# A hybrid decoder layer on eight cores: MLP transposes by DMA, five orders in the mixer, a last tile ended by halves, masks loaded later

### What is the reference?

```python
def layer(x, c, ...):
    mod = (jax.nn.silu(c) @ w_ada + b_ada)[:, None, :]
    sh1, sc1, g1, sh2, sc2, g2 = jnp.split(mod, N_MOD, axis=-1)
    h = rmsnorm(x, norm1_g) * (1 + sc1) + sh1
    m, gla_new, conv_new = mixer(h, gla_state, conv_state, w_in, w_gate_up, b_gate, gla_norm_g, w_conv, w_out)
    x = x + g1 * m
    h = rmsnorm(x, norm2_g) * (1 + sc2) + sh2
    f = jnp.square(jax.nn.relu(h @ w_up)) @ w_down
    x = x + g2 * f
    return x, gla_new, conv_new

def mixer(h, gla_state, conv_state, w_in, w_gate_up, b_gate, gla_norm_g, w_conv, w_out):
    proj = h @ w_in                       # q, k, v, gz, r, bg, cg, hin
    ...
    o, gla_new = gla_recurrence(q, k, v, logd, gla_state)
    o = rmsnorm(o, gla_norm_g) * jax.nn.silu(r)
    u = cg * hin
    u_full = jnp.concatenate([conv_state, u], axis=1)
    yc = bg * sum(w_conv[j] * u_full[:, j:j + L] for j in range(CONV_K))
    return jnp.concatenate([o, yc], axis=-1) @ w_out, gla_new, conv_new
```

### Which lines change?

Seven things are changed. (1) From MLP tile 4 on (`DT`), the transposes of `xn` are DMA transposes, started by the SP queue, straight into `h2T`; VectorE then scales and shifts in place, and TensorE waits for that (`h2_ready`). (2) TensorE does the output projection of tile 7 ahead of tile 9's `gz`. (3) At k = 10 VectorE does the state additions `kve` 2 and 3 earlier. (4) At k = 4 it does `og` 3 before the scaling of `T` 5. (5) At k = 16 TensorE does `B` before the second MLP transpose, and VectorE `yc` before its scaling. (6) The last tile's second half of `down` comes after its first; add, square, scale and store are split by halves. (7) The identity alone and the vectors are loaded first; masks, selectors and the gate's weight only when the fourth `w_ada` part has landed. The float identity is gone.

```diff
...
+DT = NT + 4
...
-C_ID, C_EP, C_ES, C_SMT = 0, 128, 256, 384
-C_BG, C_WC, C_NG, C_GG, C_BA = 400, 402, 414, 430, 434
-NCF = 482
+C_BG, C_WC, C_NG, C_GG, C_BA, C_EP, C_ES, C_SMT = 0, 2, 14, 30, 34, 82, 210, 338
+NCF = 354
 CB_ID, CB_MP, CB_MS, CB_SP, CB_SS = 0, 128, 256, 384, 640
...
 def make_consts():
-    cf = np.zeros((128, C_BG), np.float32)
+    cf = np.zeros((128, NCF), np.float32)
     s = np.arange(128)[:, None]
     t = np.arange(128)[None, :]
-    cf[:, C_ID:C_ID + 128] = (s == t)
     cf[0, C_EP:C_EP + 128] = 1.0
...
         head, mid, end = late_outs(k)
+        if k == SPOS:
+            yield "out", head
         yield "gz", k
         yield "H", k
-        if head is not None:
+        if head is not None and k != SPOS:
             yield "out", head
...
             yield "mod", MOD_AT[k]
-        yield "T", (k + 1 if k < LAST else NT + 1)
+        if k < LAST:
+            yield "T", k + 1
         if k == SPOS + 1:
...
             yield "kvs", 7
+        if k == LAST:
+            yield "T", NT + 1
         yield "qk", k
...
             for n in norms_in(u):
-                yield "T", n
+                if n < DT:
+                    yield "T", n
         if u in SEL_IN:
...
-        ident_f = cst_f[:, C_ID:C_ID + 128]
         ident_b = cst_b[:, CB_ID:CB_ID + 128]
-        in_cst, in_cT, in_brow, in_us = sem("in_cst"), sem("in_cT"), sem("in_b_row"), sem("in_u_s")
+        in_cst, in_cst2, in_cT, in_brow, in_us = sem("in_cst"), sem("in_cst2"), sem("in_cT"), sem("in_b_row"), sem("in_u_s")
         in_ada = [sem(f"in_ada{i}") for i in range(3)]
...
         relu_done = sem("relu_done")
+        y_last, f_half = sem("y_last"), sem("f_half")
+        in_T, h2_ready, h2_scaled = [sem(f"in_T{i}") for i in range(2)], sem("h2_ready"), sem("h2_scaled")
         block = E(nc.Block())
-        CONSTS_IN = 16 * 3
+        CONSTS_IN = 16 * 2
...
+        def h2_tile(j):
+            return h2T[(j // 2) % 2][:, :, (j % 2) * 128:(j % 2 + 1) * 128]
+        def transposed(n):
+            return in_T[n % 2], 16 * len([m for m in range(DT, n + 1) if m % 2 == n % 2])
+        def h2_count(j):
+            return len([m for m in range(DT - NT, j + 1) if m != SPOS])
...
                     emptied(("bgz", 0))
+                    pe.wait_ge(in_cst2, 48)
                     pe.matmul(pb[b][:, :], lhsT=wg_sb[0:16, i * 128:(i + 1) * 128], rhs=gzb, start=True, stop=True).then_inc(full[b], 1)
...
                         for j in block_tiles(b8):
-                            emptied(("T", NT + j))
+                            if NT + j < DT:
+                                emptied(("T", NT + j))
+                            else:
+                                pe.wait_ge(h2_ready, h2_count(j))
                         if b8 == SPOS // 2:
...
                         emptied(("up", i, f))
-                    a = aT[i % 5]
-                    for t in range(len(block_tiles(b8))):
-                        for half in range(2):
-                            key = ("down", b8, t, half)
-                            b = take(key) if e == 0 else U[key][0]
-                            for kc in range(4):
-                                m = pe.matmul(pb[b][:, :], lhsT=a[:, kc * T + t * 128:kc * T + t * 128 + 128],
-                                              rhs=wdn_sb[e][:, kc, half * 512:(half + 1) * 512],
-                                              start=(e == 0 and kc == 0), stop=(e == NE - 1 and kc == 3))
-                            if e == NE - 1:
-                                m.then_inc(full[b], 1)
+                    parts = [(i, t, half) for t in range(len(block_tiles(b8))) for half in range(2)]
+                    if i == NU - 2:
+                        parts = [(i, 0, 0)]
+                    elif i == NU - 1:
+                        parts = [(i, 0, 0), (i - 1, 0, 1), (i, 0, 1)]
+                    for u, t, half in parts:
+                        e = u % NE
+                        key = ("down", b8, t, half)
+                        b = take(key) if e == 0 else U[key][0]
+                        for kc in range(4):
+                            m = pe.matmul(pb[b][:, :], lhsT=aT[u % 5][:, kc * T + t * 128:kc * T + t * 128 + 128],
+                                          rhs=wdn_sb[e][:, kc, half * 512:(half + 1) * 512],
+                                          start=(e == 0 and kc == 0), stop=(e == NE - 1 and kc == 3))
+                        if e == NE - 1:
+                            m.then_inc(full[b], 1)
...
                         act.wait_ge(xn_read, i - 1)
+                    elif i >= DT + 2:
+                        act.wait_ge(*transposed(i - 2))
                     elif i > 1:
...
                         act.wait_ge(x1_added, 2 * SPOS)
+                        act.wait_ge(in_cst2, 48)
                     if i >= 4:
...
                         act.activation(out=rl[(n - 1) % 2], in_=pb[b][:, :], func=AF.Relu).then_inc(relu_done, 1)
+                elif what == "fin" and i == LAST:
+                    x = xr[x_slot(NT + i)]
+                    act.wait_ge(fin_done, LAST - 1)
+                    act.wait_ge(y_added, 2 * LAST + 1)
+                    act.activation(out=xn[0][:, 0:512], in_=x[:, 0:512], func=AF.Square, scale=1.0 / 32, accum_out=ss[:, 0:1]).then_inc(f_sq, 1)
+                    act.wait_ge(f_sq, LAST + 1)
+                    act.activation(out=ss[:, 1:2], in_=ss[:, 0:1], func=AF.Identity, bias=eps_ap).then_inc(f_half, 1)
+                    act.wait_ge(y_last, 1)
+                    act.activation(out=xn[0][:, 512:1024], in_=x[:, 512:1024], func=AF.Square, scale=1.0 / 32, accum_out=ss[:, 2:3]).then_inc(f_sq, 1)
+                    act.wait_ge(f_sq, LAST + 2)
+                    act.wait_ge(f_half, 1)
+                    act.activation(out=ssf[:, 1:2], in_=ss[:, 2:3], func=AF.Ln, bias=ss[:, 1:2]).then_inc(f_ln, 1)
+                    act.wait_ge(f_ln, LAST + 1)
+                    act.activation(out=ssf[:, 2:3], in_=ssf[:, 1:2], func=AF.Exp, scale=-0.5).then_inc(f_rstd, 1)
                 elif what == "fin":
...
                     x = xr[x_slot(NT + i)]
-                    filled(("T", max(n for n in range(NT, min(NT + 2 * (i // 2) + 4, 2 * NT)) if n % 2 == 0)))
+                    last = max(n for n in range(NT, min(NT + 2 * (i // 2) + 4, 2 * NT)) if n % 2 == 0)
+                    if last < DT:
+                        filled(("T", last))
+                    else:
+                        act.wait_ge(*transposed(last))
                     act.wait_ge(y_added, 2 * (i + 1))
...
                     yield "kve", 1
+                    yield "kve", 2
                 if k in MOD_AT:
...
                 if k == SPOS + 1:
-                    yield "og", k - 1
-                    yield "r", k
-                    yield "kve", 2
+                    yield "kve", 3
+                if k < LAST and k != NB:
                     yield "T", k + 1
-                    yield "kve", 3
+                yield "og", k - 1
+                if k == NB:
+                    yield "T", k + 1
+                yield "r", k
+                if k == SPOS + 1:
                     yield "kve", 4
                     yield "kve", 5
-                else:
-                    yield "T", (k + 1 if k < LAST else NT + 1)
-                    yield "og", k - 1
-                    yield "r", k
+                if k == LAST:
+                    yield "yc", k
+                    yield "T", NT + 1
+                    continue
                 if end is not None:
...
                                       op0=ALU.mult).then_inc(xn_ready, 1)
+                elif what == "T" and i >= DT:
+                    dve.wait_ge(modpost, 4)
+                    for j in (8, 9):
+                        emptied(("mod", j))
+                    dve.wait_ge(*transposed(i))
+                    if i == NT + SPOS:
+                        for half in range(2):
+                            take_tmp(half)
+                            tmp_read[half] = (mod_s, 2)
+                        dve.tensor_tensor(out=by_seq(tmpG[:, :]), in0=h2_tile(SPOS).rearrange("p k (s t) -> p k s t", s=16), in1=mod_bc(2),
+                                          op=ALU.mult).then_inc(h2_scaled, 1)
+                    else:
+                        for kc in range(8):
+                            d = dve.tensor_scalar(out=h_dst(i, kc), in0=h_dst(i, kc), scalar1=modT[:, 2, kc, 0:1],
+                                                  scalar2=modT[:, 3, kc, 0:1], op0=ALU.mult, op1=ALU.add)
+                        d.then_inc(h2_ready, 1)
                 elif what == "T":
...
                     dve.wait_ge(el_ready, 1)
+                    dve.wait_ge(in_cst2, 48)
                     for q in range(4):
...
                                               in1=G[0 if j != SPOS else 1][:, half * 512:(half + 1) * 512], op=ALU.mult).then_inc(free[b], 1)
+                    if i == NBLK - 1:
```

(45 more changed lines are left out.)

### Where does the old version spend its time?

One profiled execution on the slowest core, in us unless ns is written; L12 is line 12 of the kernel. 1 busy time (PEld: TensorE's weight loads), 2 busy tenths in 40 slices (PEclk: granted clock), 3 DMA queues, 4 the chain that ended last, 5 costly groups with the idle time before them and its releaser, 6 DMA issues.

```text
span 885.6 us, 18899 instructions; the slowest of 8 cores (881.1 to 885.6 us)
## 1 busy us (share of the span) xinstructions
PE 805.1 (91%) x6867; PEld 552.2 (62%) x6966; DVE 368.8 (42%) x705; ACT 312.7 (35%) x800; POOL 238.5 (27%) x266
## 2 busy tenths in 40 slices
PE   0379979899979999999999999999999999999995
PEld 0334556577757777686666666666666666666663
DVE  0224725546464665562334253252532534425231
ACT  2245343436563554543223232232322322223121
POOL 2300336547665646642011020020200202002021
PEclk9999999999999999999999999999999999999998
DMA  8999512856422886599932002030020200201010
GB/s 191 168 183 172 100 52 72 186 196 121 97 58 74 208 156 134 143 157 189 176 81 95 1 26 72 1 96 1 5 91 1 95 2 1 95 1 48 1 47 25
DMA packets 16976, 80.19 MB, mean 91 GB/s; under 512 B 2020, under 2 KB 2804, under 8 KB 12152
## 3 DMA queue, kind: packets, MB, share of 16 engines
q0 software_dynamic: 5616, 39.36, 26.7%
q1 hardware_dynamic: 11272, 39.64, 13.6%
HBM read 96.65 MB, written 20.12 MB: 132 GB/s over the span
## 4 chain that ended last, share of the span: by engine, by line
PE 87%; DMA 4%; issue 2%; DVE 2%; ACT 2%; POOL 1%; SPq 0%; POOLq 0%; DVEq 0%; ACTq 0%
PE pb L546 55%; PE pb L741 26%; DMA wmix<-w_in_vg 2%; DMA wg_sb<-w_gate_up 2%; PE pb L592 1%; PE pb L633 1%; PE pb L575 1%; PE pb L656 0%; PE pb L702 0%; PE pb L669 0%; PE pb L671 0%; ACT late L972 0%; DVE hT L1215 0%; DVE late L1313 0%; PE pb L684 0%
## 5 line engine op out<-in xcount | busy, mean ns | idle before, releaser
L546 PE MATMUL pb<-h2T,wmix 128*128 128x256 bf16 (+3 forms) x1285 | 157.0, 280 | 6.7 <-DMA wmix<-w_in_vg 6.4
L1609 POOL TENSOR_TENSOR xr<-xr,tmpG 128x512 f32<-128x512 f32 x34 | 42.1, 1269 | 397.2 <-DVE tmpG L1373 397.2
L546 PEld LDWEIGHTS pb<-h2T,wmix 128*128 128x128 bf16 (+1 forms) x1288 | 120.6, 98 | 42.3 <-issue 9.3
L546 PE MATMUL pb<-h2T,wpre 128*128 128x256 bf16 (+1 forms) x1152 | 124.7, 267 | 0.0
L1013 ACT ACTIVATE er<-pb 128x512 f32<-128x512 f32 x68 | 40.7, 598 | 227.1 <-PE pb L546 227.1
L546 PEld LDWEIGHTS pb<-h2T,wpre 128*128 128x128 bf16 x1152 | 107.5, 98 | 18.5
L546 PE MATMUL pb<-hT,wmix 128*128 128x128 bf16 (+1 forms) x1768 | 111.5, 224 | 4.8 <-POOL hT L1507 2.8
L546 PEld LDWEIGHTS pb<-hT,wmix 128*128 128x128 bf16 (+1 forms) x1768 | 104.4, 100 | 9.0 <-issue 6.1
L1013 ACT ACTIVATE u_p<-pb 128x512 f32<-128x512 f32 x68 | 40.6, 598 | 81.6 <-PE pb L546 81.6
L1363 DVE SCALAR_TENSOR_TENSOR hT<-pb,er 128x512 bf16<-128x512 f32 x28 | 19.3, 691 | 90.0 <-ACT er L1013 90.0
L1554 POOL TENSOR_TENSOR xr<-xr,tmpG 128x512 f32<-128x512 f32 x30 | 37.8, 1266 | 70.0 <-DVE tmpG L1287 70.0
(11 more groups left out here) (202 smaller groups left out, 1149.4 us busy)
## 6 DMA issues: line engine op xcount, KB each, us to landing
wpre<-w_ada POOLq DMA_DIRECT2D x12, 1024.0 KB, 15.9
xr<-x_spill SPq DMA_DIRECT2D x17, 512.0 KB, 3.3
yp<-xr SPq DMA_DIRECT2D x16, 512.0 KB, 2.7
x_spill<-xr SPq DMA_DIRECT2D x15, 512.0 KB, 4.8
xr<-xp SPq DMA_DIRECT2D x11, 512.0 KB, 4.4
wpre<-w_up POOLq DMA_DIRECT2D x4, 1024.0 KB, 11.0
wmix<-w_up POOLq DMA_DIRECT2D x4, 1024.0 KB, 20.7
wmix<-w_down POOLq DMA_DIRECT2D x4, 1024.0 KB, 20.0
```

The lines of the kernel that those rows point to most:

```text
L546: m = pe.matmul(out, lhsT=lhsT(kc), rhs=rhs(kc), start=(kc == 0), stop=(kc == nk - 1))
L1609: pool.tensor_tensor(out=x[:, half * 512:(half + 1) * 512], in0=x[:, half * 512:(half + 1) * 512], in1=tmpG[:, half * 512:(half + 1) * 512 ...
```

### How long did it take before?

| what | value |
|---|---|
| time, median of 3 runs | 888.48 us (887.67 to 962.55) |
| profiled execution | 887.16 us; span 885.6 us on the slowest core (881.1 to 885.6 over the cores) |
| PE busy | 805.1 us, 91% |
| DVE / ACT / POOL busy | 368.8 / 312.7 / 238.5 us |
| granted TensorE clock, mean per core | 0.986 to 0.991 |
| PE busy, 0 to 45 us | 7.59 us, DMA share 0.95 |
| PE busy, 110 to 180 / 180 to 260 / 260 to 340 / 340 to 420 us | 59.84 of 70 / 75.44 of 80 / 73.44 of 80 / 76.98 of 80 us |
| PE busy, 540 to 620 / 700 to 780 us (the MLP) | 79.42 / 79.37 of 80 us, DMA share 0.09 / 0.15 |
| PE busy, 865 us to the end | 11.07 of 21 us |
| issue to landing | `cst_b` 16.2, `cst_f` 17.7, `wmix<-w_in_vg` 20.4, `xr<-x_spill` 3.3 us |

### What did the forecast say?

TensorE was taken to set the pace in the MLP, ordered waits in the mixer, full DMA at the start. Gains of 6.0 (MLP), 5.7 (mixer), 1.6 (end) and 0.5 (start) summed to 13.8 us: 875 us, range 867 to 886.

### What happened to the run time?

The edit cost 0.62% of the run time.

| | before | changed |
|---|---|---|
| time, median | 889.5 us (5 runs) | 895.24 us (5 runs) |
| profiled execution | 887.16 us | 895.24 us |
| its span, slowest core | 885.6 us | 893.7 us |
| granted TensorE clock, mean per core | 0.986 to 0.991 | 0.977 to 0.984 |
| core span (told below) | 884.7 us | 889.3 us |

The ratio changed over before is 1.0062, 95% interval [1.0040, 1.0083]: slower by 0.6%, where 1.6% less was forecast. In many executions two or more cores show a granted clock under 0.97 and take longer whatever the kernel, so a ratio is taken only from executions without such cores, and the tables also give the core span, the median span over all cores above 0.97.

The account below looks back on a forecast made before the run.

Parts of the forecast that it names:

- the mixer's 5.7 us of gain: Mixer: output projection, state additions and later MLP transpose save about 7 us, less 1.4 us for the swap at tile 4.
- the start's 0.5 us of gain: Start: masks only change places under a full DMA queue; weights TensorE waits for come about 0.5 us earlier.
- MLP transposes off TensorE: MLP: thirteen tiles lose their TensorE transpose, 0.46 us each, 6.0 us saved; DMA transposes hidden within near 7 us.
- The last tile by halves: Tail: GpSimd's 2.48 us of additions become a half addition on VectorE; square, scaling, store halved or overlapped; about 1.6 us saved.
- The earlier state additions at k = 10: Mixer: doing the state additions earlier saves about 2.4 us.
- The earlier output projection fills the 2.77 us wait at tile 9: Mixer: the output projection, moved earlier, fills TensorE's 2.77 us wait at tile 9.
- The later MLP transpose saves most of 2.12 us: Mixer waits: moving the MLP transpose later saves most of a 2.12 us wait.
- The swap of VectorE's steps at k = 4: Mixer, tile 4: first row waits for GpSimd until 130.13 us, next tile's 2.1 us scaling behind it; 1.4 us lost.
- The masks only change places under a full DMA queue, 0.5 us earlier: Start: moving the masks' loads leaves DMA full, and the weights TensorE waits for come about 0.5 us earlier.
- The named way to the other side: MLP: DMA transposes 10 us over slack stall TensorE at seven block starts, 70 us, about 944 us; over 2% slower: 0.10.

### Why was the prediction wrong?

The forecast was 13.8 us less, and the kernel became 5.7 us slower (889.5 to 895.24). The main cause has two parts, and each part's number comes from undoing it. The constants loaded late made TensorE's gate product wait 6.52 us for a semaphore that counts three loads, of which it uses one, and cost about 7.5 us: with the loads put back the kernel took 886.38 us. (The 6.52 us are of the slowest core, and 2.49 to 5.93 us on the others; the median span of a core fell by 5.9 us.) Three of the order changes in the mixer, at k = 4, 9 and 16, cost another 10.6 us together: with them undone too, the median span of a core was 872.8 us instead of 883.4. Against that stand gains that came as forecast, in the MLP, the tail and at k = 10; they are read from the two traces, and no run undid one of them alone.

In the sum, the mixer's 5.7 us of gain were 8.2 us of loss in the trace of the slowest core, and the start's 0.5 us of gain were 7.5 us of loss. Point by point:

- MLP transposes off TensorE, 6.0 us forecast: right. Between the second product of the MLP and its last, TensorE gained 5.8 us; a pair takes 6.95 us throughout, and the DMA transposes land in 3.1 us (median), inside the pair that was taken as their slack.
- The last tile by halves, 1.6 us forecast: right, 1.8 us (7.7 us from the last product to the end instead of 9.5).
- The earlier state additions at k = 10, 2.4 us forecast: right, 2.2 us between the traces.
- "The earlier output projection fills the 2.77 us wait at tile 9": wrong, and here the mechanism failed, not a size. The step took the wait in front of a product as room for any other work, and did not ask what the moved work itself waits for. The projection needs ScalarE's copy of the transposed half. In the trace of before ScalarE does it at 223.16 us, behind 3.88 us of casts and a norm, 0.95 us after the product that it was to precede had started (222.21 us), and has it done at 224.30 us, 4.9 us after the wait began (219.44 us). So TensorE waited 5.32 us for ScalarE instead of 2.77 us for GpSimd, and kept tile 9's first product back. With only this one of the three orders kept, the median span of a core was 3.5 us longer.
- "The later MLP transpose saves most of 2.12 us": the wait did shrink, to 0.33 us, but the step forgot its other end. VectorE's scaling of that tile went behind a product that waits for GpSimd's convolution, and the MLP's first product needs the scaling: 4.22 us of new wait. With only the orders of k = 16 kept, 3.7 us more.
- The swap of VectorE's steps at k = 4, taken as a loss of 1.4 us: the mechanism was right, VectorE waits for GpSimd with the next tile's scaling behind it; 1.6 us when kept alone, 2.4 us in the stretch of the changed kernel around it.
- "The masks only change places under a full DMA queue, 0.5 us earlier": wrong. The bytes did only change places, and the weights came even 2.4 us earlier (the first gate projection at 45.95 us instead of 48.38; 1.6 us between the medians of the eight cores). What it left out is which semaphore the first reader of the late loads waits on, and that a load issued at about 40 us under a full queue lands 5.8 (16 KB), 11.5 (192 KB) or 17.7 us (136 KB, the last issued) later. The row for it was in the profile of before: `cst_f` took 17.7 us there too. With the loads as late but a semaphore for each, the gate product started at 51.91 us without a wait, and that kernel took 885.31 us in one execution: late masks are free, a shared count is not.
- The named way to the other side, DMA transposes that take 10 us more than their slack, did not come: they land in 3.0 to 4.6 us, and TensorE was busy 80.00 of the 80 us from 700 to 780 us. The time left the range by waits of a few microseconds, not by the new operation.
- No term of the sum counted TensorE's clock. Behind the wait at the start TensorE ran at a granted 0.50, 1.2 GHz, for about 8 us, and lost 4.1 us more; the first MLP product took 6.16 us instead of 3.66 behind its wait, and the projection of tile 7 took 5.09 us instead of about 3.6.

### What carries over to other kernels?

Before a step is moved forward into another step's wait, look up in the trace when each of its own inputs is ready; before a step is moved back, look up who needs its output. Give every load that an early reader uses a semaphore of its own when loads are put off: a reader that waits for a count of several waits for the slowest. Price a new TensorE wait of some microseconds as the wait and, possibly, slower products behind it: here 6.5 us of waiting brought 4.1 us more, and other waits brought nothing.

### What did the runs show of the hardware?

DMA transposes of 128 x 1024 bf16 tiles within SBUF took 1.23 to 1.34 us on the issuing queue and 3.0 to 4.6 us to land, next to reloads of 512 KB at 3.6 us, and no stretch of the MLP was slower for them. The Trainium skill (Advanced Engine Details and Errata, X-Bar Transpose (TRN2)) calls such transposes as fast as plain transfers; the trace differs at this size: 3.1 us in the median for a transpose of 256 KB, 2.1 us for each of the plain 256 KB stores of the last tile. The stores go to device memory at the quiet end of the kernel, so the two are not quite alike.

A wait in front of TensorE can cost twice: in the changed kernel the granted clock was 0.50 from 58 to 66 us behind an idle 6.52 us, and 0.57 from 396.4 to 402.4 us behind the 4.22 us wait at the MLP's first product. It need not: before, the product behind the 2.77 us wait at tile 9 took 2.50 us, and the same product of the next tile, without a wait, 2.51 us; yet on core 5 of the changed kernel a wait of 2.49 us at the gate product was followed by a clock of 0.50. So the length of the wait alone does not decide it, and what does is not shown here. The forecast had counted waits only.
